# Another order of the token slots over the partitions in a mixture-of-experts gather

## What was changed

The array `iP` is filled by two iotas instead of one. Before, within each quarter of 32 partitions, partition 4b + c (b from 0 to 7, c from 0 to 3) takes slot b + 8c: consecutive slots lie four partitions apart. After, partition q of the first half takes slot q, and in the second half partition 64 + j takes slot 127 - j, so the second expert's first token lies on partition 127 and the next ones below it. The counts of the semaphore go up by one for the added iota.

```diff
-            HS = P // 4
...
-                dve.wait_ge(s_iota, 9)
+                dve.wait_ge(s_iota, 10)
...
                 def iota(t, pattern, base, mult):
-                    nc.gpsimd.iota(t[:], pattern, base=base, channel_multiplier=mult, allow_small_or_imprecise_dtypes=True).then_inc(s_iota, 1)
-                iota(i8, [[1, 8]], 0, 0)
-                iota(i64, [[1, NE]], 0, 0)
-                iota(iP, [[HS, P // HS], [1, 8], [8, HS // 8]], 0, 0)
-                iota(iN, [[1, NIP]], 0, 0)
-                iota(val, [[P, NT], [T, 2]], 1, 1)
+                    nc.gpsimd.iota(t, pattern, base=base, channel_multiplier=mult, allow_small_or_imprecise_dtypes=True).then_inc(s_iota, 1)
+                iota(i8[:], [[1, 8]], 0, 0)
+                iota(i64[:], [[1, NE]], 0, 0)
+                iota(iP[:, 0:C], [[1, C]], 0, 0)
+                iota(iP[:, C:P], [[-1, C]], P - 1, 0)
+                iota(iN[:], [[1, NIP]], 0, 0)
+                iota(val[:], [[P, NT], [T, 2]], 1, 1)
...
-                pool.wait_ge(s_iota, 8)
+                pool.wait_ge(s_iota, 9)
...
-                pe.wait_ge(s_iota, 9)
+                pe.wait_ge(s_iota, 10)
```

## What the kernel has to compute

```python
group_p = softmax(xf @ w_group_router); g_w, g_idx = top_k(group_p, 1)
in_group = take_along_axis(e_logits, g_idx[:, :, None], axis=1)[:, 0]
e_w, e_idx = top_k(softmax(in_group), 2)
gate = g_w * (e_w / sum(e_w)); expert = g_idx * 8 + e_idx
...
a, b = split(x_blk @ w_up[e], 2)          # w_up[e]: 1024 x 512
y_blk = (silu(a) * b) @ w_down[e]         # w_down[e]: 256 x 1024
...
y = segment_sum(yb * weight, token)
```

## The kernel as it stood

| what | value |
|---|---|
| median of 3 runs | 1313.22 us (1311.6 to 1314.69) |
| the profiled execution | 1311.6 us, span 1309.7 us |
| TensorE matmul busy | 1115.4 us (85%) |
| VectorE, ScalarE, GpSimd busy | 627.1, 321.0, 244.6 us |
| bytes moved by DMA | 289.69 MB |
| chain of waits, share of the span | DMA 24%, TensorE 15% |
| in it, DMA of up weights | 12% (`qkvT`), 9% (`wup`) |
| in it, the up product on TensorE (L2566) | 9% |

### One profiled run, no edit

One profiled execution on the slowest core, in us unless ns is written; L12 is line 12 of the kernel. 1 busy time (PEld: TensorE's weight loads), 2 busy tenths in 40 slices (PEclk: granted clock), 3 DMA queues, 4 the chain that ended last, 5 costly groups with the idle time before them and its releaser, 6 DMA issues. The chain is left out here.

```text
span 1309.7 us, 16737 instructions
## 1 busy us (share of the span) xinstructions
PE 1115.4 (85%) x6245; PEld 730.0 (56%) x6246; DVE 627.1 (48%) x928; ACT 321.0 (25%) x691; POOL 244.6 (19%) x347
## 2 busy tenths in 40 slices
PE   5999899998788885999879988778889978863996
PEld 4888788876677774888433333333323323322885
DVE  5699999985677865322621111111111111125674
ACT  5211211115555534222321110000101000013332
POOL 4000100002765551000111121111111211100120
PEclk9999999999899987999789999999999989895998
DMA  6111111100000103732989999999999999996431
GB/s 213 33 49 33 47 50 49 49 17 1 2 2 2 66 2 125 308 123 97 365 345 413 422 424 424 424 425 424 425 423 422 423 424 424 426 374 254 140 118 64
DMA packets 72456, 289.69 MB, mean 221 GB/s; under 512 B 12809, under 2 KB 38602, under 8 KB 55754
## 3 DMA queue, kind: packets, MB, share of 16 engines
q1 hardware_dynamic: 59328, 266.92, 51.3%
q0 software_dynamic: 9456, 16.80, 3.4%
q10 hardware_dynamic: 3610, 5.11, 1.1%
HBM read 272.54 MB, written 33.82 MB: 234 GB/s over the span
## 5 line engine op out<-in xcount | busy, mean ns | idle before, releaser
L2566 PE MATMUL ps_u<-wup,xgT 128*64 128x512 f32 x704 | 165.8, 626 | 30.1 <-DMA wup<-in_w_up_dram 27.7
L94 PE MATMUL ps_b<-n_hi,wh 128*128 128x512 f32 x384 | 157.2, 409 | 1.2 <-DVE wl L431 1.2
L94 PE MATMUL ps_b<-n_hi,wl 128*128 128x512 f32 x384 | 151.5, 394 | 0.0
L94 PE MATMUL ps_b<-n_lo,wh 128*128 128x512 f32 x384 | 151.3, 394 | 0.0
L2434 DVE TENSOR_TENSOR hb<-sil,ps_u 128x256 f32<-128x256 f32 x32 | 13.5, 421 | 283.8 <-ACT sil L2340 283.8
L2566 PEld LDWEIGHTS ps_u<-wup,xgT 128*64 128x64 f32 x704 | 55.3, 144 | 138.7 <-issue 133.4
L2566 PE MATMUL ps_u<-qkvT,xgT 128*64 128x512 f32 x320 | 80.2, 658 | 17.0 <-DMA qkvT<-in_w_up_dram 17.0
L94 PE MATMUL ps_y<-wg_hi,hx 128*128 128x512 f32 x256 | 82.5, 399 | 2.5 <-DVE hx L2508 2.5
L94 PEld LDWEIGHTS ps_b<-n_hi,wh 128*128 128x128 f32 x384 | 73.2, 191 | 16.7 <-issue 2.9
L94 PEld LDWEIGHTS ps_b<-n_hi,wl 128*128 128x128 f32 x384 | 72.7, 189 | 16.2
L94 PEld LDWEIGHTS ps_b<-n_lo,wh 128*128 128x128 f32 x384 | 73.0, 190 | 14.9 <-issue 1.0
(11 more groups left out here) (379 smaller groups left out, 2047.7 us busy)
## 6 DMA issues: line engine op xcount, KB each, us to landing
wup<-in_w_up_dram SPq DMA_DIRECT2D x44, 2048.0 KB, 33.1
qkvT<-in_w_up_dram SPq DMA_DIRECT2D x20, 2048.0 KB, 32.3
zT<-in_w_down_dram SPq DMA_DIRECT2D x22, 1024.0 KB, 33.9
convT<-in_w_down_dram SPq DMA_DIRECT2D x22, 1024.0 KB, 33.5
wraw<-in_w_in_dram SPq DMA_DIRECT2D x24, 512.0 KB, 4.3
qkvT<-in_w_down_dram SPq DMA_DIRECT2D x10, 1024.0 KB, 31.7
wdn_h<-in_w_down_dram SPq DMA_DIRECT2D x10, 1024.0 KB, 36.6
convT<-y_rows SPq DMA_DIRECT2D x16, 512.0 KB, 4.7
```

Of the source, the lines that this page charges most:

```text
L94: ins = nc.tensor.matmul(ps, lhs[a], rhs[b], start=first and k == 0, stop=last and k == 2)
L2566: last = nc.tensor.matmul(ps_u[k][HC[c], :], xgT[k][:, j, HC[c]], wup[w][c][:, j, :], start=j == 0, stop=j == NJ - 1)
```

## A guess before measuring

The prediction took DMA to bound the expert stage: 1.1 more rows on the fullest engine x 32 pairs x 2 x 174 ns = 12 us, about 10 us of it reaching the end, so 1323 us, range 1312 to 1333.

## On the chip

New time over old: 1.0111, so slower.

After the change the kernel takes 1328.39 us (median of 4 runs, 1325.57 to 1329.51) against 1313.55 us before, 14.8 us more: a ratio of 1.0111, 95% interval 1.009 to 1.0133. The profiled execution has a span of 1325.0 us against 1309.7 us.

The account below looks back on a forecast made before the run.

Parts of the forecast that it names:

- the imbalance: Row gathers and scatters of the expert stage: fullest DMA engine gets about 5.6 instead of 4.5 rows per expert, 1.1 more.
- bound by the weights' DMA: Expert stage: DMA engines busy all the time (share 1.01, 424 GB/s), TensorE busy 80.21 of 100 us and 108.25 of 133.
- The price of a row: Gathers and scatters: 712 us of the rows' queue over about 4,100 rows of 4 KB, 174 ns each.
- what the three weight slots hide: Expert stage: most of the 12 us, about 10 us, reaches the end; rival, imbalance hidden there or rows dealt in turn: same 0.20.
- The second iota: Filling of `iP`: the added iota costs nothing; 428 ns for 128 columns, 147 to 190 for 8 and 64.

## Afterwards

### Why the prediction was right, and where its size was off

The prediction said that the kernel would become slower by about 10 us, because the same rows fall more unevenly on the DMA engines. It became slower by 14.8 us, inside the range that it gave (1312 to 1333 us), and the cause is the one that it named; one term of its sum, the imbalance, was too small.

**What sets the pace.** The prediction took the expert stage to be bound by the weights' DMA. The trace after the change agrees: in the chain of work that ended last, the waits for up weights stay the long links, the first begins at the same time (749.5 us against 749.9), and the lag grows from there to 13.5 us when the last tokens of the stage are turned. A part that the prediction did not have: three of the seven up products in the chain ran 8.8 us at a granted clock of 0.81 instead of 7.1 us at 1.00, behind waits of 2.2 to 3.2 us instead of 0.8 to 1.7 us, and all seven together take 3.0 us more. The clock alone does not explain the loss. At a mean granted clock of 0.938 the kernel before took 1311.2 and 1315.2 us, and the kernel with only the second half of the partitions in the new order took 1326.6 us.

**The main cause.** The loss goes with the rows on the fullest DMA engine, reckoned with four adjacent partitions and the four 32 further on as one engine's share. That engine has 151 rows over the 32 pairs of experts with the order before and 203 after the change, by the router's counts. Orders that put 178, 203, 203 and 223 rows on it took 7.9, 13.2, 13.7 and 21.2 us more than the kernel before, the change itself (203) 14.8 us. Filling only the second half of the partitions downwards gave a slowdown of 13.2 us, so that half sets the time nearly by itself. Undoing the reversed direction alone left 13.7 us, so the direction has no measurable part in it. With ranks stepping by eight partitions, the 16 landing events (read as one from each DMA engine) of a weight transfer queued at the end of the stage came in two groups of eight, at 1161.4 to 1161.7 us and at 1178.0 to 1184.5 us. Eight engines with 19 to 63 rows and eight with 205 to 223 are what this assignment gives for that order; shares of eight adjacent partitions would make it even, and it cost 21.2 us. The Trainium skill (DMA: Bandwidth & Descriptors, The descriptor swizzle) states this assignment for a transfer to 128 partitions. The runs agree with it for gathers and scatters with skipped rows.

**The size of the imbalance was too small.** The prediction estimated 5.6 rows per expert on the fullest engine instead of 4.5, an excess of 1.1. By the router's counts it is 203 / 32 = 6.3 instead of 151 / 32 = 4.7, an excess of 1.6. Tokens scatter by 12.3 per expert where it took ten, and the experts of the second halves have more rows (1,102) than those of the first (946).

**The price of a row, and what reaches the end.** The prediction took 174 ns, all packet time of the rows' queue shared out over its rows. In the trace the 4,096 packets of 4 KB took 163 ns each on the mean; the rest of that time belongs to 5,360 packets of 4 bytes. It then took off a sixth for what the three weight slots hide, which leaves 145 ns of a row for the end. Measured there, one more row on the fullest engine costs between 127 ns (13.2 us by 52 rows, each gathered and scattered) and 147 ns (21.2 us by 72 rows, twice). The runs give price and hidden part only together, and together they were about right: with the counted 52 rows, 52 x 2 x 145 ns would be 15.1 us, against 14.8 measured. The lag was 13.5 us at the end of the stage and 15.3 us at the end of the span, so nothing was given back later.

**The second iota** was forecast to cost nothing, and it cost nothing: two of 180 ns stand for one of 428 ns, and the stage begins 0.5 us earlier than before.

What stays open: whether the limit is the DMA engine or the side of SBUF that its partitions lie on (the runs move both together), and whether the total over the stage counts or the fullest engine of each pair, whose sums lie close (43 rows more after the change where the total has 52). For the total speaks that the lag adds up: from the first to the last of the 32 landing events of one refill of up weights (two transfers), a slot of the kernel after took 13.2 us at 768 us and 29.9 us at 970 us.

### What to carry to other kernels

In this kernel a stream of large loads keeps all DMA engines busy, and the row transfers beside it cost time by their fullest engine, not by their bytes. Where rows may be skipped, choose the partition of each slot so that a partly filled tile loads all engines alike: here slots in steps of four partitions are 14.8 us better than a tile filled from its ends. Steps must fit the assignment, since steps of eight look as even and were the worst of the orders tried, so test an assumed assignment with an order that would be good under its rival.

### What the runs showed of the hardware beyond the prediction

The mean DMA share does not show the imbalance while work is queued. After the change it is 1.01 at 425 GB/s from 840 to 940 us, as before, though the stream lags: light engines go ahead with later weights. The landing events show this. Of one refill of a weight slot, the first event came at 847.3 us after the change and at 852.6 us before, the last at 871.2 us and at 866.8 us: the earliest engine is ahead and the latest behind. The mean share shows it only where engines run dry, with 0.97 and 394 GB/s from 940 to 1000 us (1.01 and 422 before) and 0.66 and 257 GB/s in the 20 us behind the last tokens (0.97 and 396 before). Over the overflow block the time from the first to the last event of a refill fell from 29.9 to 18.3 us, which fits light engines that had no queued work left there. The loss has to be looked for in the lag along the chain and in the spread of the landing events.
